# Expert mixture of a two-layer diffusion backbone: one 32-column tiling, gate and up together, down one expert later, rows added in DRAM

**Profile.** One profiled execution on the slowest core, in us unless ns is written; L12 is line 12 of the kernel. 1 busy time (PEld: TensorE's weight loads), 2 busy tenths in 40 slices (PEclk: granted clock), 3 DMA queues, 4 the chain that ended last, 5 costly groups with the idle time before them and its releaser, 6 DMA issues. The chain is left out here.

```text
span 2339.4 us, 27222 instructions
## 1 busy us (share of the span) xinstructions
PE 2041.7 (87%) x10928; PEld 814.8 (35%) x10928; DVE 705.7 (30%) x1519; ACT 341.2 (15%) x778; POOL 119.0 (5%) x131
## 2 busy tenths in 40 slices
PE   3999768984999999999999799996788599888888
PEld 1556555341222222222222244444554133222222
DVE  3004456045221311222212333207952422111112
ACT  2002333010000000000000222204531000000000
POOL 0001000111000000000000000003301000000000
PEclk6999877996999999999999999999999799999999
DMA  8520501845779788797797500101022699999998
GB/s 327 227 108 1 180 1 54 325 157 193 259 270 304 256 291 288 251 313 268 258 316 258 208 2 7 72 0 35 22 101 99 249 408 409 409 409 409 409 409 323
DMA packets 136094, 519.59 MB, mean 222 GB/s; under 512 B 13256, under 2 KB 16072, under 8 KB 132960
## 3 DMA queue, kind: packets, MB, share of 16 engines
q1 hardware_dynamic: 132496, 507.61, 58.8%
q0 software_dynamic: 3536, 11.14, 1.5%
HBM read 511.28 MB, written 7.44 MB: 222 GB/s over the span
## 5 line engine op out<-in xcount | busy, mean ns | idle before, releaser
L1248 PE MATMUL ps<-ring,arena 128*64 128x512 f32 x3072 | 772.6, 611 | 55.2 <-ACT arena L1346 18.5
L1248 PEld LDWEIGHTS ps<-ring,arena 128*64 128x64 f32 x3072 | 176.8, 136 | 469.1 <-issue 348.0
L1253 PE MATMUL ps<-ring,arena 128*32 128x256 f32 x3072 | 245.8, 392 | 0.0
L1473 PE MATMUL ps<-ring,arena 128*128 128x512 f32 x512 | 225.2, 596 | 1.4 <-PEq L336 1.4
L1363 DVE TENSOR_TENSOR resid<-resid,ps 128x512 f32<-128x512 f32 x180 | 123.7, 688 | 294.1 <-PE ps L1275 294.1
L1275 PE MATMUL ps<-arena 128*128 128x512 f32 (+1 forms) x360 | 177.9, 617 | 4.1 <-issue 3.4
L1253 PEld LDWEIGHTS ps<-ring,arena 128*32 128x32 f32 x3072 | 60.4, 108 | 313.0 <-issue 313.0
L1406 DVE SCALAR_TENSOR_TENSOR arena<-ps,arena 64x512 f32<-64x512 f32 x64 | 48.0, 750 | 354.3 <-PE ps L1253 207.8
L1007 PE MATMUL ps<-ring,arena 128*128 128x512 f32 x320 | 141.8, 601 | 1.2 <-PEq L763 1.2
L1473 PEld LDWEIGHTS ps<-ring,arena 128*128 128x128 f32 x512 | 96.4, 192 | 115.2 <-issue 115.2
L1341 ACT ACTIVATE arena<-ps 128x512 f32<-128x512 f32 x32 | 19.1, 597 | 669.3 <-PE ps L1253 405.3
(11 more groups left out here) (147 smaller groups left out, 1542.4 us busy)
## 6 DMA issues: line engine op xcount, KB each, us to landing
ring<-in_exp_w_gate SPq DMA_DIRECT2D x128, 1024.0 KB, 5.1
ring<-in_exp_w_up SPq DMA_DIRECT2D x128, 1024.0 KB, 7.9
ring<-in_exp_w_down SPq DMA_DIRECT2D x128, 1024.0 KB, 9.7
ring<-in_ada_w SPq DMA_DIRECT2D x8, 3072.0 KB, 10.4
ring<-in_ada_w SPq DMA_DIRECT2D x8, 2048.0 KB, 7.3
ring<-in_od_w_in SPq DMA_DIRECT2D x12, 1024.0 KB, 7.2
arena<-mods SPq DMA_DIRECT2D x20, 512.0 KB, 7.2
ring<-in_ada_w SPq DMA_DIRECT2D x8, 1024.0 KB, 11.7
```

The source lines that it names most:

```text
L1248: last = nc.tensor.matmul(bank(bx, 0, (1, 512), p=64 * half, n=64), lx, view(ring, w0 + half * 512, (1, 512)), start=(k == 0), stop=(k == ...
L1253: last = nc.tensor.matmul(bank(bc, cc, (1, 256), p=32 * q, n=32), lc, view(ring, w0 + q * 256, (1, 256)), start=(k == 0), stop=(k == KT - 1))
L1473: last = nc.tensor.matmul(bank(j % 4), view(arena, HT_AT + k * W1 + hT_cols(cb, t), (1, P)), view(ring, cb * 4 * SLOT + k * 512, (1, 512)) ...
```

**Starting point.**

| | us |
|---|---|
| runs of the kernel before | 2344.71, 2348.19, 2349.31 |
| median | 2348.19 |
| span of the profiled execution | 2339.4 |
| layer 0's mixture, first to last dense matmul | 572.1 to 1316.4 |
| first transposes of layer 1's first norm stage | 1338.6 |
| layer 1's mixture, first dense matmul to the end | 1841.0 to 2339.4 |

**Reference program.**

```python
def expert_choice_ffn(h, w_router, w_gate, w_up, w_down):
    cap = 2 * n // 16                       # 64 rows per expert for x, 32 for the context
    aff = softmax(h @ w_router)
    gate, idx = top_k(swapaxes(aff, 1, 2), cap)
    xs = h[idx]                             # the rows that each of 16 experts takes
    a, u = xs @ w_gate[e], xs @ w_up[e]     # 1024 x 1024 each
    y = (silu(a) * u) @ w_down[e] * gate
    return zeros_like(h).at[idx].add(y)
# layer 0: x and ctx both:  x = x + g2 * expert_choice_ffn(h_x, ...);  ctx likewise
# layer 1: x alone;         the result is the output
```

**Patch.** What it does:

- In the dense steps every call has 32 stationary columns and 512 outputs, in four column tiles: x's 64 rows become two groups of 32 rows for each half of the outputs. For the context, gate and up share one call group (the two halves of gate and the two of up), and in down two k tiles run side by side, whose sums DVE adds afterwards.
- Gate and up advance together, chunk kk of gate with chunk kk of up; the loads come in that order (`GU_ORDER`).
- The down product of expert e-1 runs after gate and up of expert e. PE's order is gate_up(e), turn_x(e+1), down(e-1), turn_h(e).
- `SX`, `IOTA`, the scatter matmuls and the adds to `resid` are gone. `resid` is copied to DRAM in `norm_stage(layer, 2)` (`keep_resid`: `h_sum` and `c_sum` in layer 0, the output itself in layer 1), and POOL adds each expert's rows there with an indirect DMA that adds (`add_rows`), one after another, each waiting for the one before. In layer 0 SP loads the sums back into `resid` after the last of them, behind `load_odd`.
- The scale g2 is loaded by halves for 64 and 32 partitions instead of whole for 128; `top_k` makes fewer tables.
- All loops are written out; no register is used.

The diff, cut:

```diff
+        def keep_resid(sp, layer, tiles):
+            for t in range(tiles):
+                dst = total_x(layer)[t * P:(t + 1) * P, :] if t < XT else c_sum[(t - XT) * P:(t - XT + 1) * P, :]
+                sp.dma_start(dst, view(resid, t * D, (1, D))).then_inc(sem(f"kept{layer}"), 16)
...
+                    load_gate_up(1)
+                    for e in range(2, EXPERTS):
+                        load_gate_up(e)
+                        load_down(e - 1)
+                    load_down(EXPERTS - 1)
                     if layer == 0:
                         load_modulation(sp, 1, 1)
-                        at = (EXPERTS - 1) * 10
-                        freed = (("w_used", at + 2), ("w_used", at + 4), ("w_used", at + 6), ("gu_ps", EXPERTS),
-                                 ("w_used", at + 9), ("y_ps", EXPERTS))
+                        g0, d0 = (EXPERTS - 1) * 4, (EXPERTS - 1) * 4
+                        freed = (("gu_used", g0 + 2), ("gu_used", g0 + 4), ("gu_used", g0 + 2), ("gu_used", g0 + 4),
+                                 ("d_used", d0 + 2), ("d_used", d0 + 4))
                         for cb, (used, count) in enumerate(freed):
                             sp.wait_ge(sem(used + n), count)
                             load_odd(sp, (cb,))
-                    else:
+                        sp.wait_ge(sem("x_added" + n), 16 * EXPERTS)
                         for t in range(XT):
...
+                            sp.dma_start(view(resid, t * D, (1, D)), h_sum[t * P:(t + 1) * P, :]
+                                         ).then_inc(sem(f"sum_in{t}"), 16)
+                        sp.wait_ge(sem("c_added" + n), 16 * EXPERTS)
...
+                    def add_rows(e):
+
+                        pool.wait_ge(sem("y_out" + n), e + 1)
+                        if e:
+                            pool.wait_ge(sem("x_added" + n), 16 * e)
+                        nc.gpsimd.indirect_dma_start(total_x(layer).rearrange("t (h d) -> (t h) d", h=2),
+                                                     bass.IndirectOffsetOnAxis(ap=view(offs, e * 3, (1, 1)), axis=0),
+                                                     yo(e % 2), None, compute_op=ALU.add
+                                                     ).then_inc(sem("x_added" + n), 16)
...
+                    def x_rows(at, ch, k, tokens):
+
+                        for s in range(4):
+                            last = nc.tensor.matmul(bank(at, 0, (1, 512), p=32 * s, n=32), tokens(k, s % 2), w(ch, k, s // 2),
                                                     start=(k == 0), stop=(k == KT - 1))
+                        return last
...
+                        for kk in range(4):
+                            pe.wait_ge(sem(f"w{layer}_{kk}"), 16 * (e + 1))
+                            pe.wait_ge(sem(f"w{layer}_{4 + kk}"), 16 * (e + 1))
+                            for k in (2 * kk, 2 * kk + 1):
...
+                                x_rows(G_BANK, kk, k, lambda k, g: xs(par, k, g))
...
+                                last = x_rows(U_BANK, 4 + kk, k, lambda k, g: xs(par, k, g))
+                                if has_c:
+                                    for s in range(4):
+                                        last = nc.tensor.matmul(bank(C_BANK, 0, (1, 512), p=32 * s, n=32), xsc(par, k),
+                                                                w(kk + 4 * (s // 2), k, s % 2),
+                                                                start=(k == 0), stop=(k == KT - 1))
...
+                    turn_x(0)
...
+                    gate_up(0)
+                    turn_x(1)
+                    turn_h(0)
+                    for e in range(1, EXPERTS):
+                        gate_up(e)
+                        if e + 1 < EXPERTS:
+                            turn_x(e + 1)
+                        down(e - 1)
+                        turn_h(e)
+                    down(EXPERTS - 1)
```

More of the change, by code:

```diff
@@ L345, in _ @@
                             sp.dma_start(dst, hb(t)).then_inc(sem(f"h_saved{n}{t % HBUF}"), 16)
+                    if which == 2:
+                        keep_resid(sp, layer, tiles)
                     if prefetch:
@@ new lines, in _ @@
+                    gather(0)
+                    gather(1)
+                    for e in range(EXPERTS):
+                        if e + 2 < EXPERTS:
+                            pool.wait_ge(sem("xs_ps" + n), e + 1)
+                            gather(e + 2)
+                        if e:
+                            add_rows(e - 1)
+                    add_rows(EXPERTS - 1)
+                    pool.wait_ge(sem("x_added" + n), 16 * EXPERTS)
+                    if has_c:
+                        pool.wait_ge(sem("c_added" + n), 16 * EXPERTS)
@@ new lines, in down @@
+                    def down(e):
+                        pe.wait_ge(sem("hT_out" + n), (e + 1) * NC)
+                        if e:
+                            pe.wait_ge(sem("y_out" + n), e)
+                            if has_c:
+                                pe.wait_ge(sem("yc_out" + n), e)
+                        for kk in range(4):
+                            pe.wait_ge(sem(f"w{layer}_{8 + kk}"), 16 * (e + 1))
+                            for k in (2 * kk, 2 * kk + 1):
+                                last = x_rows(Y_BANK, 8 + kk, k, hx)
+                            if has_c:
+                                for s in range(4):
+                                    k = 2 * kk + s // 2
+                                    last = nc.tensor.matmul(bank(YC_BANK, 0, (1, 512), p=32 * s, n=32), hc(k),
+                                                            w(8 + kk, k, s % 2), start=(kk == 0), stop=(kk == 3))
+                            last.then_inc(sem("d_used" + n), 1)
@@ L1421, in _ @@
+                    dve.wait_ge(sem(f"kept{layer}"), 16 * (TT if has_c else XT))
+                    hidden(0)
+                    for e in range(1, EXPERTS):
+                        hidden(e)
+                        rows_out(e - 1)
+                    rows_out(EXPERTS - 1)
                     if layer == 0:
```

418 lines of the change are left out of this document (175 added, 243 removed).

**Outcome.** The edit saved 7.2% of the run time.

The kernel after takes 2179.73 us, the median of 4 runs (2178.33 to 2181.93), beside 2348.74 us of the kernel before on the same chip: a ratio of 0.9285, 95% interval 0.927 to 0.930. It is 169 us faster where 190 were forecast; 2158 was predicted, so 21.7 us of the gain are missing. A second measurement gave 2178.92 us, ratio 0.9275 (0.9252 to 0.9298). The span of the profiled execution is 2176.9 us.

What follows compares the result with a forecast made beforehand. The prediction took layer 0 as bound by TensorE and layer 1 by bytes. Layer 0 -216.7, the gap between the layers +20.3 and layer 1 +6.5 gave -190 us: 2158 us, range 2136 to 2210.

Steps and rivals of the forecast that it cites:

- cold clock: Layer 0's matmuls: part of a 1.8 us term, together with the first stall at expert 0 (about 1.3 us).
- I cost them at nothing: PE's new waits in the mixture: for work released 10 us or more before, so no cost.
- without that cover each is at most the 1.4 us: PE's new waits in the mixture: if not covered by earlier release, each costs at most 1.4 us.
- DMA in layer 0: Layer 0's mixture: DMA needs 33.7 us per expert against PE's 33.0, loads land early, so PE stays the bound.
- The gap: PE between layer 0's last matmul and layer 1's first transposes: 42.5 us, not 22.2, ending on sums' loads behind weights; +20.3 us.
- keep_resid ... Nothing: Norm stages: stores of resid ahead of the prefetch on SP's queue are hidden by top_k's 24 us of DVE steps; no cost.
- Dear adding: Rival, both layers: 3.3 us per adding DMA, layer 0 +60 us, layer 1 +30, time 2248 us; 16 in 100.
- The hidden gap: Rival, between the layers: the next layer's od weight loads are no obstacle, time 2138 us; 8 in 100.
- Exposed loads: Rival, layer 0: 32-column weight loads (0.108 us) don't hide, +124 us, time 2282 us; 2 in 100.
- the sequencer: Rival, layer 0: matmul records capped at 56 ns each, +13 us, time 2171 us; within the forecast's range, no own chance.
- Code loading: Rival, layer 0: each of 35 instruction blocks stalls PE 6.2 us, +217 us, time 2375 us; 5 in 100.
- Layer 1 slower: Layer 1, bound by bytes: adding by DMA costs time, the tail gets shorter; +6.5 us, bounds -3 and +37.

Runs made afterwards that it cites:

- sums_on_act: The kernel after with the six loads of the sums back into resid issued by ACT on its own queue, not by SP: 2164.35 us.
- plain_write: The kernel after with indirect DMAs that write the rows in place of adding them (the sum is lost): 2162.91 us.
- no_adding: The kernel after without its accumulating DMAs, so the mixture's rows are computed and never added: 2148.47 us.
- after_again: The kernel after, unchanged, measured a second time: 2178.92 us, ratio 0.9275 to the kernel before.
- the best kernel: The kernel after with edits between the layers (sums on ACT's queue among them) and the kernel before's top_k and mixture in layer 1: 2145.19 us.
- no_delay: The kernel after with the down product of each expert right behind its own gate and up, loads in that order: 2241.32 us.

**Why the prediction was right, and where it was off.**

**Layer 0: right.** 32.95 us per expert against 33.0, with the step at 2.57. The experiments split the 13.4 us that an expert became shorter, with the tiling taken on the kernel before and the delay on the kernel after: tiling 6.4 (46.4 to 40.0), the delay 3.4 (36.4 to 32.95), and the remaining 3.6 (40.0 to 36.4) for the scatter, the regrouped transposes and the rest, which no run separates. The 5.5 us that layer 0 ended late are three small terms: the start at 572.2 instead of 571.0 (first gather, first context copy); "cold clock" was put at too little, the first step of 24 records took 5.12 us (572.17 to 577.29) at a granted clock of 0.5, 2.6 us lost and 0.5 counted; and a wait of 2.3 us in front of the last down product. "I cost them at nothing" was wrong for this one wait: expert 15 has no gate and up of a next expert between two down products, so DVE's work on expert 14's rows lay open. The trace shows no cost of it in the end: SP issues the next weights without a pause (1093.78 to 1128.39), and the gap is shorter by as much.

**The delay: right in sign, mis-sized, without harm to the sum.** The step "without that cover each is at most the 1.4 us" missed that waits add up and that TensorE's clock can fall behind them.

**DMA in layer 0: right.** It moved 397 GB/s from 650 to 1050 with TensorE never waiting.

**The gap: right mechanism, too small.** It ended on the loads of h_sum as forecast, at 49.8 instead of 42.5 us. What failed are the bytes and their rate. The window of after from t0+13 to the last landing (t0, the end of gate and up of expert 15, is 1081.1; columns as rows 2):

```profile
1094.00:1146.00 52.00, 10.51 (x96) 3.63 (x96) 3.27 (x5) 4.07 (x7) 4.45 (x4) 0.66 1.03 371
```

371 GB/s for 52 us are 19.3 MB. The sum had 17.8 MB from t0+13 on (weights, modulation, sums): the rest of the last down chunks and the last addings were still to be moved, 1.5 MB or 3.7 us. And it had 409 GB/s, by which 19.3 MB take 47.2 us, 4.8 less. Together that is 8.5 us, of which 1.5 were allowed: the sum gave this stretch 45 us (t0+13 to t0+58) for bytes of 43.5. So the last landing came 7.0 us late. The last square sum ended 9.7 us later against t0 than forecast (1150.35 against t0+59.6); the other 2.7 us are ACT's, which works through the tiles one after another and loads a table ahead of the last (1.28 us), so its last sum ended 4.3 us behind the last landing and not 1.6. The gap itself grew by 7.3 only, as the last matmul was 2.3 us late. The DMA engines were busy all the time (share 1.03) at the lower rate, and not only while rows were being added: from 1120 to 1133 us, with input weights alone on the way, it was 386 GB/s.

**Between the layers' mixtures: +8.2 us, where I had -0.8.** 2.5 us are "keep_resid ... Nothing": the stores stand ahead of the prefetch on SP's queue, and it wasn't top_k but the end of the norm stage that waited. The rest lies in stages whose code the change doesn't touch, attention (+2.5) and the output projection (+2.8), in which the granted clock was lower. Windows of before, then of after, end of attention and start of the projection:

```profile
1717.00:1732.30 15.30, 10.06 (x109) 7.62 (x107) 11.20 (x29) 7.64 (x21) 0.00 (x0) 1.00 0.01 2
1732.30:1748.00 15.70, 15.65 (x37) 7.07 (x38) 1.38 (x2) 0.00 (x0) 2.14 (x2) 1.00 0.95 330
```

```profile
1535.00:1551.00 16.00, 11.31 (x108) 8.55 (x106) 11.10 (x29) 7.36 (x20) 0.00 (x0) 0.88 0.00 1
1551.50:1570.00 18.50, 18.40 (x37) 8.06 (x38) 1.38 (x2) 0.00 (x0) 2.04 (x2) 0.84 0.87 315
```

Over the 14 profiles the projection takes either 55.2 us, with the clock granted in full (8 of them, sums_on_act, plain_write and no_adding among them), or 57.2 to 58.0 at 0.95 to 0.97 (6). Attention takes 145.4 and 145.9 us in the two kernels with the structure of before and 146.6 to 149.8 in the twelve with after's. The profile of after_again was to tell whether this is scatter between executions, and it speaks against it: attention 148.5 us after 148.4, the projection 58.0 both times, at the same clock of 0.951. So the same kernel gave the same loss twice, and other kernels with the same code in these stages gave less. What sets the lower clock there was not tested and stays open; it may well belong to the price of the change.

**The time around the span: a wrong step that hid this.** I took 8.8 us as lying around the span. For every run the record has the time and the span, and they are 1.8 to 2.1 us apart (2178.66 and 2176.9 for the profiled execution of after). So the profiled execution of before took about 2341.2 us, 7 less than its median; two of the nine executions timed beside after_again were as quick (2340.90 and 2341.33). Where in the kernel such an execution is quicker isn't known. The span missed the forecast by 27.4 us. Between the span of after and its median lie 2.8 us and not 8.8, which gave back 6.0. By this luck the time missed by 21.7 only.

**Layer 1: right mechanism.** 32.5 us per expert (forecast 32.7) at 402 GB/s. The misses are 2.8 us up to the last weights and 2.8 in the tail. Of the first, 1.4 us lie at the start: the first pair of chunks came free 5.8 us after the first matmul and not 4.4, with the granted clock at 0.5 until 1670.0. For the rest, the sum had the full rate up to the last weights, and the last 25 us (2140 to 2165) ran at 345 GB/s. By the 402 before them that is about 3.5 us, of which the cheaper adding (1.16 and not 1.28, 15 times) gave back 1.8. Two of the experts took 34.1 us (no_adding has two that are 1.3 us longer too), but they aren't where time was lost, as DMA moved its 402 GB/s through them. The window of the first:

```profile
1819.98:1854.04 34.06, 24.85 (x201) 7.58 (x202) 1.44 (x2) 1.76 (x4) 2.58 (x2) 0.95 1.03 402
```

The tail is the chain of after, last part (start, us, what):

```profile
2156.74 9.25 DMA ring<-in_exp_w_down
...
2166.03 1.97 PE ps L1301 x16
...
2168.02 0.76 DVE arena L1414
...
2169.05 1.56 POOL out_x L1236
```

POOL's issue of an adding DMA takes 1.56 us, not the 0.95 of a gather (in plain_write it takes 0.99, so it is the addition), and from its end to the end of the span it is 6.3 us, not 4.6.

**The rivals.** Dear adding (3.3 us each) falls: 1.16. The hidden gap falls: the loads of weights were an obstacle, and another queue for the sums takes 14.7 us of it away. Exposed loads and the sequencer fall. Code loading falls: from 600 to 1090 us 36 blocks with 0.59 MB of instructions were loaded, one more than it counted, and no matmul between 600 and 1080 us waited for anything. "Layer 1 slower" was right: adding is free where TensorE binds and costs 13 us with its tail where bytes bind, since there matmul and DVE did the scatter in time that nobody needed.

**What to carry to other kernels.**

Price a change once for each stage by what binds it there: the same scatter by DMA was free in layer 0 and cost 13 us in layer 1, and the best kernel uses each form where it is hidden. A load that ends the critical chain should not stand behind bulk loads that nobody needs yet, and a stage ends only when the slowest issuer is through its list. Compare the time of the profiled execution with the median before building on its span. And look at stages whose code a change doesn't touch: here two of them took 2.5 and 2.8 us longer at a lower granted clock, alike in both profiles of the same kernel.

**What was not expected of the hardware.**

- Behind 3.5 us of waits in the middle of dense matmuls, none longer than 2.2 us, TensorE ran at half pace: 16 records in 3.64 us in place of 1.92. Behind 2.4 us it did so for 10 of 16 experts. Behind the single wait of 2.3 us in after's last expert it did not.
- The granted clock falls while TensorE still waits: in no_delay it stands at 0.50 from 829.0 us on, and the wait ends at 829.6.
- An accumulating indirect DMA of 0.26 MB takes 1.16 us of full DMA queues, of which the write is 0.59; around it the rate falls to 300 GB/s for about 3 us. Slices of 0.81 us, layer 1 of after:

```profile
GB/s 408 408 413 408 408 413 408 413 413 408 403 408 408 403 418 413 403 350 300 302 343 424 424 413 423 413 434 398 403 403 413 408 413 408 408 408 413 408 413 408
```
